# A radix search for the 256th largest score: one of two searches moved from 16-bit integer keys to fp32 scores, in an eight-core hybrid attention block

**Trace summary.** One profiled execution on the slowest core, in us unless ns is written; L12 is line 12 of the kernel. 1 busy time (PEld: TensorE's weight loads), 2 busy tenths in 40 slices (PEclk: granted clock), 3 DMA queues, 4 the chain that ended last, 5 costly groups with the idle time before them and its releaser, 6 DMA issues.

```text
span 322.7 us, 4651 instructions; the slowest of 8 cores (316.6 to 322.7 us)
## 1 busy us (share of the span) xinstructions
PE 273.5 (85%) x1665; PEld 222.7 (69%) x1670; DVE 282.4 (88%) x424; ACT 188.3 (58%) x362; POOL 166.6 (52%) x117
## 2 busy tenths in 40 slices
PE   8999989998965992899889576899596999999990
PEld 8989988996865991889777444455364776675670
DVE  0686967989999699999999989999999988889786
ACT  1576377999998498999787302655000009886400
POOL 2017705368265914956923525976974005966511
PEclk9999999999978796799979985999769999999997
DMA  6998671922969994494520399102153000000002
GB/s 188 299 291 250 163 252 61 292 114 77 235 208 295 266 312 172 142 347 171 191 67 0 105 293 381 70 9 65 56 176 151 0 0 2 0 1 0 3 23 107
DMA packets 12598, 47.08 MB, mean 146 GB/s; under 512 B 2544, under 2 KB 2560, under 8 KB 10912
## 3 DMA queue, kind: packets, MB, share of 16 engines
q1 hardware_dynamic: 7936, 29.12, 28.5%
q0 software_dynamic: 4640, 17.68, 19.4%
HBM read 46.00 MB, written 1.05 MB: 146 GB/s over the span
## 4 chain that ended last, share of the span: by engine, by line
DVE 41%; PE 27%; DMA 10%; issue 10%; POOL 6%; ACT 4%; POOLq 0%; DVEq 0%; ACTq 0%
DVE mask L1356 14%; PE psum L920 10%; DMA late_w_hi<-w_tiles 3%; PE psum L926 3%; DMA x_lo_whole<-x_parts 3%; PE psum L1214 3%; DMA w_hi<-w_tiles 2%; DVE score L1384 2%; PE psum L1143 2%; DMA minus_sink<-sink 2%; PE psum L1144 1%; POOL w_lo L640 1%; POOL x_lo L640 1%; DVE score L1323 1%; PE psum L1168 1%
## 5 line engine op out<-in xcount | busy, mean ns | idle before, releaser
L1356 DVE TENSOR_SCALAR_CACHE_REDUCE mask<-key,level 128x2048 bf16<-128x2048 int16 (+1 forms) x32 | 75.0, 2344 | 0.9
L920 PE MATMUL psum<-xw_hi,w_hi 128*128 128x256 f32 (+1 forms) x112 | 35.8, 320 | 4.7 <-DVE kb_lo L1395 2.7
L839 ACT ACTIVATE mask<-key,level 128x1024 bf16<-128x1024 int16 (+1 forms) x32 | 36.6, 1145 | 1.7 <-DVE level L1346 1.2
L920 PE MATMUL psum<-xw_hi,w_lo 128*128 128x256 f32 (+1 forms) x112 | 35.0, 312 | 0.0
L920 PE MATMUL psum<-xw_lo,w_hi 128*128 128x256 f32 (+1 forms) x112 | 34.9, 312 | 0.0
L876 ACT ACTIVATE prob_hi<-psum 128x512 fp32r<-128x512 f32 x28 | 16.8, 599 | 27.7 <-PE psum L1144 22.3
L640 POOL TENSOR_TENSOR w_lo<-w_lo_whole,w_hi 128x1024 fp32r<-128x1024 f32 x12 | 29.5, 2456 | 3.5 <-DMA w_hi<-w_tiles 3.4
L920 PEld LDWEIGHTS psum<-xw_hi,w_hi 128*128 128x128 f32 x112 | 23.1, 206 | 7.1 <-issue 3.5
L920 PE MATMUL psum<-ka_ext,qa_ext 128*128 128x512 f32 x48 | 20.7, 459 | 5.7 <-DVE row_top L1466 4.0
L1143 PE MATMUL psum<-qa_mix,ka_mix 128*128 128x512 f32 x40 | 24.5, 612 | 0.8 <-DVE qa_ext L1481 0.8
L640 POOL TENSOR_TENSOR x_lo<-x_lo_whole,x_hi 128x2048 fp32r<-128x2048 f32 x3 | 13.9, 4628 | 20.9 <-ACT x_hi L717 20.9
(11 more groups left out here) (224 smaller groups left out, 897.8 us busy)
## 6 DMA issues: line engine op xcount, KB each, us to landing
x_lo_whole<-x_parts SPq DMA_DIRECT2D x8, 1024.0 KB, 7.4
w_lo_whole<-w_tiles SPq DMA_DIRECT2D x14, 512.0 KB, 8.9
w_hi<-w_tiles POOLq DMA_DIRECT2D x12, 512.0 KB, 7.0
wo_hi<-w_out POOLq DMA_DIRECT2D x8, 512.0 KB, 9.0
late_w_lo_whole<-w_tiles SPq DMA_DIRECT2D x6, 512.0 KB, 6.5
late_w_hi<-w_tiles POOLq DMA_DIRECT2D x6, 512.0 KB, 9.4
wo_lo_begin_whole<-w_out SPq DMA_DIRECT2D x6, 512.0 KB, 12.5
xw_lo_whole<-x_windows SPq DMA_DIRECT2D x2, 1024.0 KB, 13.5
```

Of the source, the lines that this page charges most:

```text
L839: nc.scalar.activation(mask[:, columns(0)], keys, ACT.Sign, scale=-1.0, bias=u, accum_out=tests[:, 0, 0:1]).then_inc(counted[0], 1)
L920: last = pe.matmul(o, a, b, start=(n == 0), stop=(n == len(triples) - 1))
L1356: v.tensor_scalar(mask[:, columns(1)], keys, u, None, ALU.is_ge, ALU.add, accum_out=tests[:, 0, 1:2]).then_inc(counted[1], 1)
```

**Timings so far.**

- median of 3 runs: 325.04 us (324.87 to 326.11)
- the profiled execution's own time: 324.49 us
- its span on the slowest core (core 2): 322.7 us (cores: 316.6 to 322.7)
- busy PE / DVE / ACT / POOL: 273.5 / 282.4 / 188.3 / 166.6 us (85 / 88 / 58 / 52%)
- chain that ended last, by engine: DVE 41%, PE 27%, DMA 10%, issue 10%, POOL 6%, ACT 4%

**Reference program.**

```python
def sparse_indexed_attention(qa, ka, va, qi, ki, wi, slopes):
    ...
    def one_block(args):
        ...
        dots = jnp.einsum('bqhd,bsd->bqhs', qi_blk, ki).astype(jnp.float32)
        score = jnp.einsum('bqh,bqhs->bqs', w_blk.astype(jnp.float32) * idx_scale,
                           jax.nn.relu(dots))
        visible = key_chunk[None, :] <= t_chunk[:, None]
        score = jnp.where(visible[None], score, -jnp.inf)
        _, idx = lax.top_k(score, k_top)          # k_top = 256
        ...                                       # attention over the 256 chosen keys, ALiBi, softmax

def hybrid_mixer(x, w_in, w_out, sinks):
    proj = jnp.einsum('bld,dc->blc', x, w_in)
    ...
    ya = sparse_indexed_attention(qa, ka, va, qi, ki, wi, slopes[0::2])
    yb = sink_window_attention(qb, kb, vb, sinks, slopes[1::2])
    y = jnp.concatenate([ya * jax.nn.silu(ga), yb * jax.nn.silu(gb)], axis=-1)
    return jnp.einsum('blc,cd->bld', y, w_out)    # then x <- LayerNorm(alpha * x + y)
```

**Change tried.** Pair 1 is now searched on the fp32 scores themselves. The bound starts at 0.0; the first step settles the sign, and each later one sets or clears one bit of the bound's float form by exclusive or. The sortable keys, the 16-bit keys and their rebuilding in mid-search go for pair 1; pair 0 keeps 16-bit keys for its first 16 steps and reads the unclipped fp32 distances in the last 16. `select(1)` reuses the signs that ACT writes into the mask in `above(1)`, and ends in a multiplication of the bf16 mask by -BIG. The constants' loads are regrouped (`heads` leaves the first group, which now waits for the second rounded piece of x), and the order strings of all engines are new. In the new `VECTOR_ORDER` 24 of pair 1's 32 counts stand ahead of pair 0's `level`; before, 22 did.

```diff
-            def sortable(p, c):
-                dve.wait_ge(sum_step, 4 * (KO[p] + c + 1024) // 512)
...
+            def sortable():
+                dve.wait_ge(sum_step, 4 * NK[0] // 512)
...
-            def begin(p, half):
+            def begin(half):
                 if half:
...
-                    step(v.tensor_scalar(dist(p), key16(p), level[:, 0, p:p + 1], 65536.0, ALU.subtract, ALU.mult))
-                    step(v.tensor_tensor(dist(p), dist(p), lows, ALU.add))
-                    step(v.tensor_scalar(key16(p).bitcast(U16), dist(p), 0.0, 65535.0, ALU.max, ALU.min))
+                    step(v.tensor_scalar(dist_0[:, :], key16_0[:, :], level[:, 0, 0:1], 65536.0, ALU.subtract, ALU.mult))
+                    step(v.tensor_tensor(dist_0[:, :], dist_0[:, :], lows, ALU.add))
...
             def count(i):
...
-                keys = key16_1[:, :] if i < 16 else key16_1[:, :].bitcast(U16)
-                v.tensor_scalar(mask[:, columns(1)], keys, u, None, ALU.is_ge, ALU.add,
+                v.tensor_scalar(mask[:, columns(1)], score[:, columns(1)], bound[:, :], None, ALU.is_ge, ALU.add,
                                 accum_out=tests[:, 0, 1:2]).then_inc(counted[1], 1)
 
             def test(i):
                 dve.wait_ge(counted[1], i + 1)
-                v.tensor_scalar(tests[:, 1, 1:2], tests[:, 0, 1:2], float(TOPK), 0.5, ALU.is_ge,
-                                ALU.subtract).then_inc(tested[1], 1)
+                v.tensor_scalar(flip[:, :], tests[:, 0, 1:2], float(TOPK), 2.0 ** (31 - i) if i else -1.0, ALU.is_lt,
+                                ALU.mult).then_inc(tested[1], 1)
 
             def move(i):
-                u = level[:, i // 16, 1:2]
+                bits = bound[:, :].bitcast(I32)
                 dve.wait_ge(tested[1], i + 1)
-                v.tensor_scalar(u, tests[:, 1, 1:2], 2.0 * step_of(1, i), u, ALU.mult, ALU.add).then_inc(moved[1], 1)
+                if i < 31:
+                    v.scalar_tensor_tensor(bits, flip[:, :], 2 ** (30 - i), bits, ALU.bitwise_xor, ALU.bitwise_xor).then_inc(moved[1], 1)
+                else:
+                    v.tensor_tensor(bits, flip[:, :], bits, ALU.bitwise_xor).then_inc(moved[1], 1)
...
             def above(p):
                 act.wait_ge(level_ok, p + 1)
-                nc.scalar.activation(mask[:, columns(p)], dist(p), ACT.Sign, scale=-1.0, bias=level_up[:, p:p + 1],
+                keys, u = (score[:, columns(1)], bound) if p else (dist_0[:, :], level_up)
+                nc.scalar.activation(mask[:, columns(p)], keys, ACT.Sign, scale=-1.0, bias=u[:, :],
                                      accum_out=n_above[:, p:p + 1]).then_inc(above_ok, 1)
...
             def select(p):
-                n, at = NK[p], slice(p, p + 1)
...
-                step(v.scalar_tensor_tensor(dist(p), rank, n_above[:, at], dist(p), ALU.is_le, ALU.add))
-                v.tensor_scalar(mask[:, columns(p)], dist(p), level[:, 1, at], -BIG, ALU.is_le, ALU.mult).then_inc(mask_ok, 1)
+                n, at, o = NK[p], slice(p, p + 1), mask[:, columns(p)]
+                if p:
+                    same, rank = same_1[:, :], rank_1[:, :]
+                    dve.wait_ge(level_ok, 2)
+                    step(v.tensor_scalar(same, score[:, columns(1)], bound[:, :], None, ALU.is_equal))
+                    step(v.tensor_tensor_scan(rank, same, same, 0.0, ALU.add, ALU.max))
+                    dve.wait_ge(above_ok, 2)
+                    step(v.tensor_tensor(n_above[:, at], n_above[:, at], rank[:, n - 1:n], ALU.add))
+                    step(v.tensor_scalar(n_above[:, at], n_above[:, at], 0.5, TOPK - 0.5 * n, ALU.mult, ALU.add))
+                    step(v.scalar_tensor_tensor(o, rank, n_above[:, at], o, ALU.is_le, ALU.is_le))
+                    v.tensor_scalar(o, o, -BIG, None, ALU.mult).then_inc(mask_ok, 1)
+                else:
...
```

```diff
             def constants(i):
...
                 elif i == 1:
-                    for dst, src in ((ident[:, :], c_ident), (halves[:, :], c_halves), (heads[:, :, :], c_heads), (minus_sink[:, :], sink)):
+                    pool.wait_ge(x_hi_ok, 2)
+                    for dst, src in ((ident[:, :], c_ident), (halves[:, :], c_halves), (minus_sink[:, :], sink)):
                         pool.dma_start(dst, src).then_inc(const_in[0], 16)
```

More of the change, by code:

```diff
@@ L194 @@
 SYNC_ORDER = """
-load_x load_w*2 load_wi load_x*3 load_w load_x load_w load_x*4 load_w load_x load_w*17 load_wo*8 load_shifts load_rows
+load_x load_w*2 load_wi load_x*3 load_w*2 load_x*4 load_w load_x*2 load_w*17 load_wo*5 load_shifts load_rows load_wo*3
 store*4
@@ L198 @@
 GPSIMD_ORDER = """
[L199 to L203, removed]
+constants*2 split_xw load_w_hi split_x load_w_hi split_x*2 split_w load_w_hi split_xw constants split_w load_w_hi
@@ L204 @@
+constants split_w load_w_hi*3 split_w load_w_hi split_w*2 load_w_hi split_w load_w_hi split_w load_w_hi constants
+load_w_hi*2 level_b split_w*3 load_w_hi level_b split_w constants split_w load_w_hi split_w load_w_hi*3 split_w level_b
+split_w constants split_w level_b split_w load_wo_hi*3 split_yb split_wo load_wo_hi*2 split_wo*2 low_a*5 split_wo
+low_a*3 load_wo_hi low_a*2 load_wo_hi*2 low_a*2 split_wo*4 add_a*11 root*2
 """
 SCALAR_ORDER = """
-round_x round_w round_wi round_w round_x*3 hi_ki round_w round_x round_w hi_ka round_x hi_qi wi_rows hi_qi leave_wi
@@ L207 @@
[L207 to L211, removed]
@@ L212 @@
-exp_a*15 leave_a exp_a*13 leave_a
+round_x round_w round_wi round_w round_x*3 round_w hi_ka round_w round_x hi_ki wi_rows hi_qi round_x leave_wi leave_va
+hi_qi round_x hi_ki relu hi_ka relu leave_va relu*2 round_x hi_ka relu hi_ki relu round_x*2 leave_va relu count relu
+count hi_ki relu*2 count hi_ka count relu count relu count hi_kb count leave_va count hi_va count leave_vb count hi_qb
+count hi_va count hi_qb count hi_qb count hi_qb count hi_va count hi_qa exp_b hi_qa count hi_va count exp_b count hi_qa
@@ L213 @@
+count hi_qa count copy_b count exp_b count place_vb count silu_b count silu_b count silu_b count silu_b count copy_b
+count copy_b count silu_a exp_b count copy_b count silu_a*2 above silu_a round_yb exp_a*6 leave_a exp_a*4 above exp_a*2
+leave_a round_ya exp_a*19 leave_a exp_a*9 leave_a
 """
 TENSOR_ORDER = """
-warm_up fill_pause warm_up*2 number warm_up keys vals keys vals keys vals weigh own keys own turn_wi vals dots*2 keys
-dots*2 vals dots keys dots vals dots keys dots vals dots keys dots vals dots*2 turn_va own*3 turn_va own*3 turn_va own
@@ L217 @@
[L217 to L225, removed]
+warm_up fill_pause warm_up*2 number warm_up keys vals keys vals keys vals weigh own*2 turn_wi keys dots vals dots keys
@@ new lines @@
+vals dots*2 keys dots*2 vals keys dots vals dots keys dots*2 vals dots*2 own*2 turn_va own*2 turn_va own turn_va own*2
+window turn_va own keep_warm*2 window turn_b window own*2 turn_vb turn_b own*4 mix_b window mix_b turn_b own mix_b own
+turn_b mix_b own*2 scan*8 turn_max project_b logits*4 values*2 logits values logits values project_b logits project_b
+values turn_sum logits*2 values logits values project_b spread scan values logits project_b values project_b values*2
+logits project_b*2 scan values scan turn_sum scan spread scan*2 project_b*2 scan project_b scan*2 project_b scan
@@ new lines @@
+project_b scan project_b scan*2 project_b scan project_a scan project_a*2 scan project_b project_a*3 turn_max
+project_lo logits project_a logits project_a logits values logits values logits*2 values logits values*2 logits values
+logits*3 values*3 logits*4 values project_lo values*2 logits values logits*2 values*2 logits values logits values
+logits values*2 logits*2 values turn_side_sum logits turn_sum values logits values logits*2 values*2 spread values
+logits values turn_side_sum turn_sum values*2 spread hold_clock project_a*6 project_lo project_a*2 project_lo
@@ L226 @@
+hold_clock
 """
 VECTOR_ORDER = """
[L228 to L240, removed]
+split_w split_x see split_w split_wi split_x*2 see low_ka split_w*2 low_ki low_qi*2 split_x begin low_ki sum*2 low_ka
+sum*2 split_x sortable sum*3 low_ki sum low_ka low_ki sum*3 low_ka sum count low_kb test move count test move count
@@ new lines @@
+test move count test move low_qb count low_va test low_va move low_qb count low_qb test move count test move low_qb
+count bias_b test begin low_qa share_b move count low_qa test move bias_b count low_va test move count test low_qa move
+count low_va bias_b share_b test move count test move low_qa count test move count test move count test move count test
+move count test move count gate_b test share_b move bias_b count test move count test gate_b move count test gate_b
+move share_b count test move count gate_b test level select scan_max move scan_max*7 place_max count test move count
@@ new lines @@
+test move count place_max test move count test move count test move count test move count share_a test move count test
```

(107 more changed lines are left out.)

**Estimate beforehand.** The prediction took DVE to bound the kernel between 60 and 260 us. Of about 17.5 us taken from DVE it counted 11 of 14 us, 3 us in select and 1 us from constants: 15 us, giving 310 us, range 303 to 318.

**After the run.** Slower: a run takes 3.1% more time than it did.

The kernel became slower: 334.49 us (median of 4 runs, 333.12 to 337.52) against 324.96 us for the kernel before (median of 4, 322.82 to 326.11). The ratio is 1.031, with a 95% interval of 1.022 to 1.041.

The account below looks back on a forecast made before the run.

Parts of the forecast that it names:

- the small steps: Small steps on DVE, forecast to save some 0.5 us in all.
- The rival named: Pair 1's fp32 counts, with twice the bytes, run at 3.1 us each: 32 add 24 us, time 334 us; slower 0.05.
- the counts keep their time: Pair 1's 32 counts on DVE read fp32 instead of 16-bit keys and stay at the old 2.34 us.
- Making the keys of pair 1: Two of three 1024-column DVE passes that make pair 1's keys go, saving 6.2 us.
- The rebuilding in mid-search: Pair 1's key rebuilding on DVE goes: 3.3 + 3.0 us, plus its first pass, about 1.3 us.
- pair 0's clipping pass: Pair 0 loses its clipping pass on DVE, saving 0.7 us.
- The discount for ACT and PE: From 60 to 180 us ACT and PE are nearly as busy, so 11 of 14 us saved on DVE count.
- The select and what hangs on it: Last pass of select(1) on DVE, 3.25 us, goes to bf16 at about 1 us; 3 us counted in select.
- The regrouped constants: Regrouped loads of constants, forecast to gain 1 us.
- The forecast's terms for DVE: The separate savings on DVE, summed in the prediction to about 17.5 us.
- The tail: The part of the kernel behind 260 us, forecast unchanged.

**Why the prediction was wrong.**

The kernel was forecast at 310 us (303 to 318) and took 334.5 us.

**The main cause.** The move that ends each of pair 1's 32 search steps was changed from an instruction with one tensor input in SBUF and a scalar pointer to one with two tensor inputs in SBUF. In that form it did not get through while POOL worked on a tensor operation, and POOL was busy for 64.6 of the 120 us from 60 to 180 us, its DMA issues included. The 32 moves of a core took 24.3 us (median of the cores) instead of 6.8 us, inside a DVE queue that is busy nearly all the time and on whose result each next count waits. With the same exclusive or given its second operand as a scalar pointer, and all else as changed, the kernel took 313.7 us, 21 us less; with the two-input form put into the kernel before, and nothing else, that kernel went from 325.4 to 347.2 us; and with the engines' old orders put back under the new search, it took 317.5 us with the scalar pointer and 339.4 us with two tensor inputs. The Trainium skill states in "SBUF — State Buffer", section "Who interferes with whom", that a DVE instruction with two SBUF inputs contends with a GpSimd instruction that reads SBUF, not with one that only writes it. The traces agree with the first half: the long moves of the changed kernel (2.83, 4.89 and 5.90 us, and 113 more) end within 0.03 us of the end of a POOL tensor operation. No run here times a move beside a POOL tensor operation that only writes; moves that ran while POOL issued a DMA took 0.16 us or less (13 in the changed kernel).

**The step that failed** was the sentence "the small steps save some 0.5 us": the moves alone cost 17.5 us more. No term and no rival allowed for two tensor inputs beside POOL's work. The trace of before had the sign of it. Its two-input products of identity and shares (128x512) took 0.69 us once and 2.11 us another time, beside a POOL operation from 236.36 to 238.74 us, while its one-input moves (128x1) kept within 203 and 215 ns on that core all through POOL's work:

```profile
214.38 0.69 DVE L1512 TENSOR_TENSOR shares<-ident,share_t 128x512 f32<-128x512 f32 x1
...
237.18 2.11 DVE L1512 TENSOR_TENSOR shares<-ident,share_t 128x512 f32<-128x512 f32 x1
```

```profile
236.36 2.38 POOL L640 TENSOR_TENSOR wo_lo_begin<-wo_lo_begin_whole,wo_hi 128x1024 fp32r<-128x1024 f32 x1
```

The new select has a second step of this kind, a sum of two 128x1 inputs: 1.06 to 1.08 us on every core, ending with a POOL operation each time.

**The rival named** for a slower kernel, fp32 counts at 3.1 us each, gave 334 us. That it is so near the measured time is chance, for its mechanism did not occur: a count took 2346 ns on fp32 and 2344 ns on 16-bit keys. The forecast that the counts keep their time was right.

**What of the gain was there** shows in the changed kernel with the scalar-pointer (one-input) move, 11.7 us under the kernel before where 15 us were forecast. Its 313.7 us lie in the forecast range, but the terms miss one way and the other. Medians over the cores, from the starts and ends of the instructions in one trace of each kernel:

| | before | after | after, one-input move |
|---|---|---|---|
| first count starts, us | 82.1 | 81.7 | 82.0 |
| last count ends | 216.8 | 231.6 | 210.2 |
| first probability piece of pair 1 on DVE | 261.3 | 271.4 | 249.9 |
| last DVE instruction ends | 315.7 | 326.2 | 305.3 |

- Making the keys of pair 1, 6.2 us: gained nothing with the new orders, since the first count starts where it did. From 60 to 82 us on core 0, DVE was busy for 20.3 us before and for 15.2 us in the one-input kernel, while ACT was busy for 20.9 of the 22 us. Much of the time taken from DVE became waiting for scores that ACT works on (5.6 us there, against 0.9 before). With the engines' old orders and the one-input move the first count starts at 77.6 us, so about 4.5 us of it can be had; those orders lose it again later (317.5 us in all).
- The rebuilding in mid-search and pair 0's clipping pass, 8.3 us together: the counts' stretch shrinks from 134.7 to 128.2 us, so 6.5 us came through. The discount for ACT and PE was in the right direction, but too small over both terms: of 14.5 us, 11 were counted and 6.5 came.
- The select and what hangs on it, 3 us forecast: from the last count's end to pair 1's first probability piece it takes 39.7 us in place of 44.5, 4.8 us less. Part of the passes' durations before was waiting on POOL too, though each has only one tensor input. The last pass, 3255 ns on core 2, began 2171 ns before the end of a POOL operation and ended 1084 ns after it. The comparison with the level took 2175 ns and ended 1086 ns after one; with POOL idle it took 1285 ns in the changed kernel. So about 2.2 us of the last pass was a wait and not work, and a pass was priced by what it happened to meet.
- The regrouped constants, 1 us: no sign of it, as the first counts start together; no run had this alone.
- The forecast's terms for DVE add up to 17.3 us, which it rounded to 17.5; that changes nothing.
- The tail, forecast unchanged: from pair 1's first probability piece to the last DVE instruction 54.4 us before, 55.4 us in the one-input kernel.

What stays open is how much each part of the new orders does. Together they are worth 4 us with the one-input move, which the intervals do not separate from nothing, and 5 us with the two-input move (334.5 against 339.4 us, runs of two sessions). It is also open why the kernels lose 21 to 22 us where the moves of a median core grow by 16 to 24 us.

**What to carry to other kernels.**

Before an instruction is put into a chain on DVE, count its tensor inputs from SBUF, however small it is: if there are two, and POOL runs tensor operations at the time, its price can be the rest of POOL's run and not its own 0.16 us. Give the second operand as a scalar pointer where it is one number per partition; here that was worth 21 to 22 us out of 325, in three pairs of kernels (the new search with the new orders, the same with the old orders, the kernel before). One tensor input alone is no safeguard for a wide pass: those of 128x2048 from fp32 to 16 bits waited for POOL as well. A group whose mean is several times its median is the sign to look for in a profile; lay its long instances beside the other engines' timelines and compare the ends.

**What the runs showed of the hardware.**

- A count over 2048 columns with its accumulator (one fp32, int16 or uint16 input, bf16 output) takes 2344 to 2346 ns in the mean (2333 to 2349 ns for the 256 of all cores in the kernel before, though 202 of them overlapped a POOL tensor operation); narrow keys bought nothing.
- An exclusive or of 128x1 int32 numbers takes 214 ns with a scalar pointer and 128 to 163 ns with two tensors when no POOL operation holds it. The slower form is by far the better one here.
- A held instruction can wait for more than the one POOL operation under way. In the changed kernel one move of 5.90 us sat behind five in a row; in the kernel before with two-input moves, one of 5.12 us sat behind two. The longest, 10.46 us, was in the changed kernel with the old orders, behind four tensor operations with a DMA issue of 0.6 us among them.
- A one-input move of 128x1 was not held by POOL's tensor operations: 357 ran wholly inside one, in three kernels, and none took over 217 ns. A one-input pass of 128x2048 from fp32 to bf16 was held: 3255 ns, ending 1084 ns after POOL's operation.
